# Gates of the delta rule inside the linear-attention stage, bounds and decay rates inside an earlier norm stage

### What does this kernel compute?

```
# block one, per token, from a projection of 48 columns ("small"): 32 for the attention's
# low-rank decay, 8 for beta, 8 for the delta rule's decay
beta    = sigmoid(small[32:40])
log_dec = -exp(a_log) * softplus(small[40:48] + dt_bias)
# block two
lower   = softmax(hg_lb_logits, axis=1)[:, 0]      # bound of the forget gates
a       = -exp(ma_a_log)                           # decay rates of the scan
dt      = softplus(u @ w_dt + ma_dt_bias);  log_a = a * dt
```

### Which lines change?

The transposes of the small columns, the sigmoid, the exponential and the softplus of the delta rule's gates become instructions of `gla_pairs`, on its engines and with five more semaphores. The loads of block two's bound logits, norm weight, step bias and decay logarithms go beside `output_product`; the bounds and the exponential of the decay rates are computed in `norm_rows`, with two more semaphores. Five short stages go away, and one step of a sixth. The tiles concerned are allocated earlier and live longer.

```diff
 def gla_pairs(core, k, hT, alrT, gate, f, dec, yT, delta):
+            small, gates, glog, tmp = delta
+            lg = gates[:, :, 2:4, :].rearrange("p c a h -> p c (a h)")
+            wide = lambda a: a.unsqueeze(1).to_broadcast([P, NC, 8])
...
# TensorE
+                for c in range(NC):
+                    mm = pe.transpose(ps[:, 4, 48 * c:48 * c + 48], alrT[:, P * c:P * c + P], k.ident[0:48, 0:48])
+                mm.then_inc(small_turned, 1)
                 pe.wait_ge(const_in, 48)
                 rates(0, 0, 0)
...
# ScalarE
+                act.preload_act_table_set("sigmoid_and_others")
+                act.wait_ge(small_turned, 1)
+                act.copy(small[:], ps[:, 4, 0:48 * NC].rearrange("p (c r) -> p c r", c=NC)).then_inc(small_ready, 1)
+                act.wait_ge(small_ready, 1)
+                act.activation(gates[:, :, 0:2, :], small[:, :, 32:40].rearrange("p c (a h) -> p c a h", a=2), ACT.Sigmoid)
                 act.preload_act_table_set("natural_log_exp_and_others")
+                act.activation(glog[:, 0, :], glog[:, 0, :], ACT.Exp).then_inc(rate_ready, 1)
                 high(0)
                 high(1)
...
                 logs(0)
+                act.wait_ge(small_abs, 1)
+                alink(act.activation(tmp[:], tmp[:], ACT.Exp))
+                act.activation(tmp[:], tmp[:], ACT.Ln, bias=1.0).then_inc(small_log, 1)
                 evict(0, K, 0)
...
# VectorE
+                dve.wait_ge(small_ready, 1)
+                link(dve.tensor_tensor(tmp[:], small[:, :, 40:48], wide(glog[:, 1, :]), ALU.add))
+                link(dve.tensor_scalar(lg, tmp[:], 0.0, None, ALU.max))
+                link(dve.tensor_scalar(tmp[:], tmp[:], 0.0, None, ALU.min))
+                dve.tensor_tensor(tmp[:], tmp[:], lg, ALU.subtract).then_inc(small_abs, 1)
+                dve.wait_ge(rate_ready, 1)
+                link(dve.tensor_scalar(glog[:, 0, :], glog[:, 0, :], -1.0, None, ALU.mult))
                 low(0)
...
                 low(3)
+                dve.wait_ge(small_log, 1)
+                link(dve.tensor_tensor(lg, lg, tmp[:], ALU.add))
+                dve.tensor_tensor(lg, lg, wide(glog[:, 0, :]), ALU.mult)
                 for h in range(H):
...
# norm_rows, VectorE (without centring)
+                    if bounds is not None:
+                        lg, top, lower, rate = bounds
+                        link(dve.tensor_tensor(top[:], lg[:, :, 0, :], lg[:, :, 1, :], ALU.max))
+                        dve.tensor_tensor(lg[:], lg[:], top[:].unsqueeze(2).to_broadcast([P, 2, 2, HG_HEADS]),
+                                          ALU.subtract).then_inc(diff_ready, 1)
+                        dve.wait_ge(bound_ready, 2)
+                        link(dve.tensor_tensor(top[:], lg[:, :, 0, :], lg[:, :, 1, :], ALU.add))
+                        link(dve.reciprocal(top[:], top[:]))
+                        dve.tensor_tensor(lower[:], lg[:, :, 0, :], top[:], ALU.mult)
+                        dve.tensor_scalar(rate, rate, -1.0, None, ALU.mult)
                     dve.wait_ge(rstd_ready, 1)
...
# norm_rows, ScalarE
                 act.preload_act_table_set("natural_log_exp_and_others")
+                if bounds is not None:
+                    act.wait_ge(diff_ready, 1)
+                    act.activation(bounds[0][:], bounds[0][:], ACT.Exp).then_inc(bound_ready, 1)
+                    act.activation(bounds[3], bounds[3], ACT.Exp).then_inc(bound_ready, 1)
...
# program
+            k.lower, k.lg, k.top = sbm("lower", [P, 2, HG_HEADS]), sbm("lower_logits", [P, 2, 2, HG_HEADS]), sbm("lower_top", [P, 2, HG_HEADS])
+            k.norm_w, k.par = sbm("hg_norm_w", [P, 1]), sbm("ma_rows", [P, 2, 2 * 32])
...
# first_block, after project(... w_in_small ...)
-            transposes(core, k, [([smallT[:, P * c:P * c + P] for c in cs], small[:, cs[0]:cs[-1] + 1, :])
-                                 for cs in (range(0, 4), range(4, 6))])
-            with core.stage("exp_ready") as (block, exp_ready):
...
-            log_sigmoids(core, k, [(small[:, :, 40:48], wide(glog_rows[:, 1, :]), lg, tmp[:], True, (lg, wide(glog_rows[:, 0, :])))])
...
-            gla_pairs(core, k, hT, smallT, b_rows, f, dec, yaT)
+            gla_pairs(core, k, hT, smallT, b_rows, f, dec, yaT, (small, gates, glog_rows, tmp))
...
# beside output_product
+            loads += [(k.lg[:], d["hg_lb"]), (k.norm_w[:], d["hg_norm_w"]), (k.par[:, 0, :], d["ma_dt_bias"].partition_broadcast(P)),
+                          (k.par[:, 1, :], d["ma_a_log"].partition_broadcast(P))]
...
# mixer_block, before gated_heads
-                load_all(core, [(lg[:], d["hg_lb"]), (norm_w[:], d["hg_norm_w"])])
-
-                with core.stage("dsteps", "diff_ready", "exp_ready") as (block, dsteps, diff_ready, exp_ready):
...
-                gated_heads(core, k, hT, lower, norm_w[:, 0:1], oT)
+                gated_heads(core, k, hT, k.lower, k.norm_w[:, 0:1], oT)
...
# mixer_block, before ssd_groups
-                    load_all(core, [(par[:, 0, :], d["ma_dt_bias"].partition_broadcast(P)),
-                                    (par[:, 1, :], d["ma_a_log"].partition_broadcast(P))])
                     project(core, k.ps, hT, d["w_in_dt"], [(0, ALL, dT[:])])
```

More of the change, by code:

```diff
@@ L505, in _, with gla_pairs @@
                 act.copy(dst, ps[0:C, n % 8, 0:R * g].rearrange("p (a b) -> p a b", a=g)).then_inc(evicted, 1)
-def gla_pairs(core, k, hT, alrT, gate, f, dec, yT):
+def gla_pairs(core, k, hT, alrT, gate, f, dec, yT, delta):
     nc, d, ps = core.nc, core.dram, k.ps
@@ L555, in gla_pairs @@
                         "u_done", "S_ready", "o_done", "sig_ready", "gate_ready", "pre_ready", "sq_ready", "ss_done", "rstd_ready",
-                        "out_done", "steps", "asteps") as (
+                        "out_done", "steps", "asteps", "small_turned", "small_ready", "rate_ready", "small_abs", "small_log") as (
                 block, w_in, const_in, mask_in, up_clear, high_ready, low_ready, lot_done, evicted, up_done,
@@ L560, in gla_pairs @@
                 u_done, S_ready, o_done, sig_ready, gate_ready, pre_ready, sq_ready, ss_done, rstd_ready,
-                out_done, steps, asteps):
+                out_done, steps, asteps, small_turned, small_ready, rate_ready, small_abs, small_log):
+            small, gates, glog, tmp = delta
+            lg = gates[:, :, 2:4, :].rearrange("p c a h -> p c (a h)")
+            wide = lambda a: a.unsqueeze(1).to_broadcast([P, NC, 8])
             @block.sync
@@ L1872, in _, with norm_rows @@
                     link(dve.scalar_tensor_tensor(out=x, in0=x, scalar=alpha, in1=y[:, n % 2, :], op0=ALU.mult, op1=ALU.add))
-def norm_rows(core, k, tiles, centre, g, b, scratch, mod=None, beside=()):
+def norm_rows(core, k, tiles, centre, g, b, scratch, mod=None, beside=(), bounds=None):
     nc, ps = core.nc, k.ps
@@ L1886, in norm_rows @@
         with core.stage("dsteps", "asteps", "sum_ready", "mean_ready", "rstd_ready", "mod_done", "halves_ready", "cols_turned",
-                        "beside_in") as (
-                block, dsteps, asteps, sum_ready, mean_ready, rstd_ready, mod_done, halves_ready, cols_turned, beside_in):
+                        "beside_in", "diff_ready", "bound_ready") as (
+                block, dsteps, asteps, sum_ready, mean_ready, rstd_ready, mod_done, halves_ready, cols_turned, beside_in,
+                diff_ready, bound_ready):
             @block.sync
@@ L2077, in first_block @@
                       (k.conds[:, 1], tiles, cols2[:, 0:2 * KD, :], b_cols2[:]),
-                      [(w[:, r, :], d["w_ada_rows"][r]) for r in range(2)])
+                      [(w[:, r, :], d["w_ada_rows"][r]) for r in range(2)], (k.lg, k.top, k.lower, k.par[:, 1, :]))
         tap("x1", xs[:])
@@ L3816, in mixer_block @@
                 dt, loga = sb3("ma_dt", [P, NC, 2, 32]), sb3("ma_loga", [P, NC, 2, 32])
-                par = sb3("ma_rows", [P, 2, 2 * 32])
+                par = k.par
                 with ExitStack() as ctx4:
@@ L3821, in mixer_block @@
                     tmp = sb4("dt_tmp", [P, NC, 64])
-                    load_all(core, [(par[:, 0, :], d["ma_dt_bias"].partition_broadcast(P)),
-                                    (par[:, 1, :], d["ma_a_log"].partition_broadcast(P))])
                     project(core, k.ps, hT, d["w_in_dt"], [(0, ALL, dT[:])])
-                    with core.stage("turned", "exp_ready") as (block, turned, exp_ready):
+                    with core.stage("turned") as (block, turned):
                         @block.vector
@@ L3830, in _ @@
                                             dT[:, NCTX:T].rearrange("p (r w) -> p w r", w=GRID_W)).then_inc(turned, 1)
[L3831 to L3836, removed]
                     flat = lambda a: a[:].rearrange("p c a h -> p c (a h)")
```

### What did one profiled run look like?

The page is one execution under the profiler, slowest core; times in us unless marked ns, Lnnn a source line. Parts: engine busy times, 40 slices in busy tenths (PEclk is TensorE's granted clock), DMA queues, the critical chain, the costliest instruction groups (busy, mean ns, idle before and its releaser), DMA issues. The chain is left out here.

```text
span 4335.9 us, 50841 instructions
## 1 busy us (share of the span) xinstructions
PE 3832.7 (88%) x19207; PEld 3074.5 (71%) x19207; DVE 2475.6 (57%) x4067; ACT 1524.7 (35%) x2294; POOL 870.4 (20%) x445
## 2 busy tenths in 40 slices
PE   6989989979998588888789979979799999999995
PEld 3778976548887577777655438867688788888884
DVE  2647860137778377777600139999755454545454
ACT  3423421035555254555510033346522232323231
POOL 0220002003333011111111014412144221212120
PEclk8989999989999799999899989989899999999997
DMA  4110003311110111111042223325655343434231
GB/s 178 44 40 28 32 17 115 127 73 45 49 49 25 51 35 44 44 44 40 20 160 92 112 98 110 119 102 192 223 202 194 113 140 102 140 102 139 103 137 42
DMA packets 135462, 403.35 MB, mean 93 GB/s; under 512 B 16368, under 2 KB 55136, under 8 KB 125664
## 3 DMA queue, kind: packets, MB, share of 16 engines
q1 hardware_dynamic: 135264, 400.68, 26.9%
HBM read 348.18 MB, written 52.45 MB: 92 GB/s over the span
## 5 line engine op out<-in xcount | busy, mean ns | idle before, releaser
L2654 POOL TENSOR_TENSOR ex_vl<-ex_v,ex_vh 128x1024 fp32r<-128x1024 f32 x80 | 191.8, 2398 | 685.7 <-ACT ex_vh L2642 685.7
L2638 ACT ACTIVATE ex_ab<-ps 128x512 f32<-128x512 f32 x80 | 47.8, 598 | 611.2 <-PE ps L346 611.2
L344 PE MATMUL ps<-ex_xh,ex_ul 128*128 128x512 f32 x640 | 250.0, 391 | 9.7 <-DVE ex_ul L2661 9.7
L344 PE MATMUL ps<-hT_high,ma_wl 128*128 128x384 f32 (+1 forms) x576 | 232.5, 404 | 25.1 <-DVE ma_wl L3608 25.1
L2680 DVE TENSOR_TENSOR ex_acc<-ex_acc,ps 128x512 f32<-128x512 f32 x160 | 109.7, 688 | 248.0 <-PE ps L346 248.0
L1822 DVE TENSOR_TENSOR mg_sg<-mg_sg,ps 128x512 f32<-128x512 f32 x32 | 22.0, 688 | 399.8 <-PE ps L1771 365.1
L345 PE MATMUL ps<-ex_xl,ex_uh 128*128 128x512 f32 x640 | 249.7, 390 | 0.0
L346 PE MATMUL ps<-ex_xh,ex_uh 128*128 128x512 f32 x640 | 249.7, 390 | 0.0
L344 PE MATMUL ps<-ex_vh,ex_al 128*128 128x512 f32 x640 | 249.0, 389 | 0.0
L345 PE MATMUL ps<-ex_vl,ex_ah 128*128 128x512 f32 x640 | 249.0, 389 | 0.0
L346 PE MATMUL ps<-ex_vh,ex_ah 128*128 128x512 f32 x640 | 249.0, 389 | 0.0
(11 more groups left out here) (539 smaller groups left out, 10355.4 us busy)
## 6 DMA issues: line engine op xcount, KB each, us to landing
ex_u<-in_peer_u SPq DMA_DIRECT2D x80, 512.0 KB, 4.2
ex_v<-in_peer_v SPq DMA_DIRECT2D x80, 512.0 KB, 4.1
gates_by_expert<-sg_gbuf SPq DMA_DIRECT2D x8, 4096.0 KB, 15.1
ma_w<-in_w_in_ma SPq DMA_DIRECT2D x48, 512.0 KB, 3.6
ev_v<-in_peer_v SPq DMA_DIRECT2D x48, 512.0 KB, 3.6
hg_w<-in_w_in_hg SPq DMA_DIRECT2D x40, 512.0 KB, 3.5
ex_g<-gates_by_expert SPq DMA_DIRECT2D x20, 1024.0 KB, 4.8
mg_wg<-in_w_merge SPq DMA_DIRECT2D x16, 1024.0 KB, 5.0
```

The lines of the kernel that those rows point to most:

```text
L344: pe.matmul(out, a[1], b[0], start=start, stop=False)
L2638: act.activation(ab[:, j % 2, :], ps[:, j % 2, :], ACT.Gelu).then_inc(h_read, 1)
L2654: pool.tensor_tensor(vl[:, j], v[:, j % 2], vh[:, j].bitcast(F32), ALU.subtract).then_inc(vl_ready, 1)
```

### How long did it take before?

| | before |
|---|---|
| time, median of 3 runs | 4338.0 us (4337.73 to 4341.3) |
| profiled execution, its own time | 4337.69 us |
| its span | 4335.9 us |
| mean granted TensorE clock | 0.946 of full speed |
| TensorE matmul busy | 3832.7 us (88%) |
| VectorE busy | 2475.6 us (57%) |
| ScalarE busy | 1524.7 us (35%) |
| GpSimd busy | 870.4 us (20%) |

### Did it help?

The kernel needs nearly the same time, 0.31% less.

| | before | after |
|---|---|---|
| time, median of 6 runs | 4339.88 us (4337.73 to 4342.58) | 4327.49 us (4318.14 to 4329.5) |
| profiled execution, its own time | 4337.69 us | 4327.85 us |
| its span | 4335.9 us | 4326.1 us |
| mean granted TensorE clock | 0.946 | 0.945 |
| TensorE matmul busy | 3832.7 us | 3846.8 us |

The ratio of the times is 0.9969, with a 95% interval of 0.9959 to 0.9979: the kernel became faster by 12.4 us, where 20 us were forecast against the first median (4338.0). The measured time lies 2.5 us above the upper end of the stated range.

What follows compares the result with a forecast made beforehand. Where the change acts no engine limits; short stages delay the next long stage's first loads. Savings of 10.4 + 5.5 + 5.0 = 20.9 us, less 0.4 and about 0.5, give 20.0 us: 4318 us, 8 in 10 between 4312 and 4325.

Steps and rivals of the forecast that it cites:

- The three starts: Pair stage, gated heads and step projection issue their first loads sooner: 10.4, 5.5 and 5.0 us saved.
- the gates' stages: Linear attention: with three short stages gone, the pair stage starts at 86.5 instead of 96.92, 10.4 us saved.
- block two's loads and bounds: Block two: with both stages gone, the heads issue at about 939.8 instead of 945.26, 5.5 us saved.
- the decay rates' loads: Load stage from 1416.16 to the projection's load at 1421.16 goes away, 5.0 us saved.
- The moved work: Pair stage and block two: moved operations fit into idle room, except two last VectorE operations costing 0.4 us.
- The bounds and rates before the row norm: Block two's row norm: about 1 us ahead of the squares, free because TensorE's modulation products set the stage's end.
- the four added loads beside the output product: Four extra loads ride beside an output product that TensorE ends; no cost was counted.
- the Exp and Ln in an idle stretch: Gates in the pair stage: Exp and Ln after the logarithms fall where ScalarE is idle; no cost counted.
- the rest of the change: Costs deducted: 0.4 us for two late VectorE operations, about 0.5 us for clearing seven more semaphores.
- The step that failed: Whole kernel: the three savings, 20.9 us less 0.4 and about 0.5, carried to the end as 20.0 us.
- a drift of the mean in the long expert stages: Expert stages: mean TensorE clock from 0.946 to 0.937, matmuls some 36 us longer, kernel 4354 us; chance of slower 0.02.

### Why was the forecast right in its direction and wrong in its size?

**Main cause.** The removed stages gave all that was counted on, 20.3 us; the miss is time at TensorE's lower clock, which later stages paid. For the gated heads this is shown by experiment, for block one it is read from the durations. The profile before and the one after differ in the gated heads by 6.75 us (470.90 and 477.65 us), with VectorE, ScalarE and GpSimd unchanged in each head. With twelve matmuls put into TensorE's pause at each head's end, which do nothing for the result, the changed kernel fell from 4328.7 to 4318.1 us and its heads from 477.65 to 467.35 us. The kernel before gained only 1.75 us by the same matmuls (4339.4 to 4337.7), so that the distance between the two kernels was 19.5 us instead of 10.7.

**The three starts.** The forecast took 10.4 us for the gates' stages, 5.5 us for block two's loads and bounds and 5.0 us for the decay rates' loads. The changed kernel's lead over the one before grew there by 10.15, 5.17 and 5.00 us. This was right.

**The moved work.** ScalarE was expected to finish the gates before its first weights arrive; it finished at 90.25 and waited until 92.62. The bounds and rates before the row norm, the four added loads beside the output product and the Exp and Ln in an idle stretch were taken as free, 0.9 us being allowed for the rest of the change; the first two starts, 0.25 and 0.33 us short of the forecast, show 0.58 us of that. Nothing in the traces speaks against this step.

**The step that failed.** The forecast summed the removed time and carried it unchanged to the end of the kernel. It named the clock, but only as a drift of the mean in the long expert stages that would cost 36 us and turn the gain into a loss, with a chance of 2%. For stretches at the lower clock that begin or lengthen in the stages between, it put nothing. The mean hardly moved, 0.946 to 0.945, and the cost did not sit in the expert stages: behind the gated heads the changed kernel's lead grew by 0.8 us more than the removed load stage gives. It sat in block one (4.57 us) and in the gated heads (6.75 us). In the heads TensorE pauses for 3 to 6 us at fixed places, and the clock falls for 3.4 or 6.8 us in or behind some of these pauses. One such fall cost 1.5 us (56.03 instead of 54.55 us for a head) or 2.6 us (57.16 instead of 54.53). Three falls more, of 6.8, 3.4 and 6.8 us, made their heads longer by 2.6, 1.5 and 2.4 us, 6.5 us in all. The rest of the stage comes to the other 0.2 us only in sum: the stretch ahead of these heads takes 1.5 us more, the tail behind the last one 1.1 us less, and two heads without a fall 0.2 us less.

**What brought the falls.** The part of the change in block two moves five small tiles ahead of all others in SBUF. With this move alone, and every stage left in place, TensorE's pause grew from 3.05 to 3.16 us in every head, the falls in the profiled heads went from two to four, and the kernel took 4343.0 us against 4339.4, a difference whose interval just touches none (ratio 0.9999 to 1.0018). With only the delta rule's gates moved into the pair stage, where the gated heads start 5.9 us sooner, the pause stayed at 3.05 us and the falls at two. So moving the tiles is enough to bring more falls, 3.8 us in the heads against the 6.75 us of the full change. But the falls are not the same ones: with the tiles alone they came at the fifth and sixth pause, in the full change at the third, fourth and seventh. Which pauses are hit hangs on something else as well; starting the changed kernel's heads 3.2 us later by a stage of loads did not move its five falls. What that is stays open, and so does why moved tiles lengthen the pause: no instruction of VectorE or ScalarE ahead of it is longer; TensorE stops 0.12 us sooner. That the longer pause itself, rather than something else of the placement, brings the falls was not tested; pauses of 3.16 us without a fall and one of 3.05 us with a fall show that it is not the length alone.

**Block one.** With only the gates moved, 4.5 us of the 10.5 us won were given back before block one's norm stage, 4.57 of 10.15 in the full change. From the last steps of the pair stage into the delta rule's stage, TensorE stays at the lower clock for 34 us before and for 41 us after the change; the stretch to the same matmul takes 37.3 and 40.0 us, which is 2.7 of the 4.57 us. Filling that stretch was not tried, so for block one the clock as the cause rests on the durations alone, and it stays open why the lower clock begins sooner and lasts longer there.

**The range.** It reached from 4312 to 4325 us and assumed that only small errors of the sum could add up. Runs of the one changed kernel already spread from 4318.1 to 4332.6 us, those of the kernel before from 4334.9 to 4346.2 us. A range for a kernel with such pauses has to be wider on the slow side by a few falls of 1.5 to 2.6 us.

### What carries over to other kernels?

In a kernel that TensorE bounds, time removed ahead of it is worth its full size only if the engine's clock behaves as before. List the pauses of TensorE that come before dense work and look at the durations of the same matmuls behind them; each place where 0.34 us may become 0.53 us is a risk of its own, and a few matmuls into a spare bank during the pause can be worth more than they cost (10.5 us in the changed kernel, but only 1.75 us, which is within the noise, in the kernel before). Moving even tiny tiles was not neutral here: it lengthened such a pause by a tenth of a microsecond, and two more falls came with it.

### What did the runs show of the hardware that was not expected?

- A pause of TensorE of 3.16 us was followed by the lower clock (0.50 of full speed) in some heads and not in others, of the same kernel, and these heads were the same in three profiles of kernels with the same tiles and heads' code (the changed kernel twice, and once with a stage of loads added), though the heads started at 934.5, 935.5 and 937.7 us.
- Five tiles of under 800 bytes per partition in all, moved in SBUF with all else left, changed the length of a pause far from their use from 3.05 to 3.16 us, while VectorE's busy time of a head stayed at 42.5 us and ScalarE's at 31.1 us.
- Repeated runs of one kernel differ with the clock: the fastest of the changed kernel's first six, 4318.1 us, had a mean granted clock of 0.948, the others, 4325 to 4330 us, 0.945 or 0.946. By the Trainium skill, "TensorE: Matmul & The Clock Gate" (Part 1: The HAM clock gate), one kernel can show different numbers of cold matmuls, those at the lower clock, from run to run. The clocks of these six runs would fit that; only the first of them has a trace, so the matmuls of the others are not counted.
